# A top-k selection by repeated maxima becomes a search for each row's 256th score by sign sums

**Profiler page.** The page is one execution under the profiler, slowest core; times in us unless marked ns, Lnnn a source line. Parts: engine busy times, 40 slices in busy tenths (PEclk is TensorE's granted clock), DMA queues, the critical chain, the costliest instruction groups (busy, mean ns, idle before and its releaser), DMA issues.

```text
span 3660.7 us, 30796 instructions
## 1 busy us (share of the span) xinstructions
PE 3472.7 (95%) x12466; PEld 1829.2 (50%) x12466; DVE 1710.2 (47%) x2758; ACT 826.3 (23%) x1726; POOL 70.4 (2%) x91
## 2 busy tenths in 40 slices
PE   7999999999999999999689999899999999999998
PEld 3556554655456445443354655574444444444443
DVE  2156191123156442236978788542224655153433
ACT  4244112002244020112234422431111000000001
POOL 0000000010000001000000000000000000000000
PEclk9999999999999999999899999999999999999999
DMA  5100121130000101110000001211000111111111
GB/s 212 51 2 12 67 76 66 46 118 32 26 1 14 37 26 58 40 38 35 29 24 29 24 29 35 75 58 46 29 18 29 46 46 44 36 46 40 41 40 63
DMA packets 49898, 163.68 MB, mean 45 GB/s; under 512 B 5296, under 2 KB 8624, under 8 KB 49085
## 3 DMA queue, kind: packets, MB, share of 16 engines
q1 hardware_dynamic: 44890, 145.82, 11.4%
q10 hardware_dynamic: 4868, 15.91, 1.3%
HBM read 157.46 MB, written 11.32 MB: 46 GB/s over the span
## 4 chain that ended last, share of the span: by engine, by line
PE 83%; DVE 13%; ACT 2%; issue 1%; SPq 1%; DMA 0%; POOL 0%; DVEq 0%; ACTq 0%; POOLq 0%
PE ps L477 42%; PE ps L1078 14%; PE ps L848 4%; PE ps L568 4%; DVE sb L2006 3%; DVE sb L2004 3%; PE ps L591 2%; PE ps L747 2%; PE ps L580 2%; PE ps L859 1%; PE ps L937 1%; PE ps L926 1%; DVE sb L1763 1%; PE ps L954 1%; DVE sb L2060 1%
## 5 line engine op out<-in xcount | busy, mean ns | idle before, releaser
L477 PE MATMUL ps<-sb 128*128 128x512 f32 (+1 forms) x3856 | 1568.5, 568 | 13.5 <-ACT sb L1402 6.7
L477 PEld LDWEIGHTS ps<-sb 128*128 128x128 f32 x3856 | 733.7, 191 | 840.2 <-issue 820.3
L1137 ACT ACTIVATE sb<-ps 128x512 f32<-128x512 f32 (+11 forms) x706 | 350.4, 512 | 1654.2 <-PE ps L477 542.5
L1078 PE MATMUL ps<-sb 128*128 128x512 f32 x1232 | 529.9, 592 | 2.9 <-DVE sb L2249 2.9
L1078 PEld LDWEIGHTS ps<-sb 128*128 128x128 f32 x1232 | 233.9, 190 | 298.2 <-issue 292.7
L848 PE MATMUL ps<-sb 128*128 128x512 f32 x512 | 237.4, 612 | 0.0
L1179 ACT ACTIVATE sb<-sb 128x512 f32<-128x512 f32 x128 | 76.0, 612 | 479.5 <-DVE sb L1965 157.6
L2004 DVE MAX8 sb<-sb 128x8 f32<-128x384 f32 (+5 forms) x192 | 171.8, 895 | 4.8
L2006 DVE MATCH_REPLACE8 sb<-sb 128x384 f32<-128x384 f32 (+5 forms) x192 | 168.2, 876 | 0.0
L1899 DVE SCALAR_TENSOR_TENSOR sb<-sb 128x1310 f32<-128x1310 f32 (+1 forms) x120 | 161.7, 1430 | 0.0
L568 PE MATMUL ps<-sb 96*128 96x512 f32 (+1 forms) x400 | 155.3, 523 | 5.2 <-ACT sb L1311 4.5
(11 more groups left out here) (191 smaller groups left out, 2818.6 us busy)
## 6 DMA issues: line engine op xcount, KB each, us to landing
sb<-in_w_in SPq DMA_DIRECT2D x73, 512.0 KB, 3.3
sb<-in_w_ada SPq DMA_DIRECT2D x48, 512.0 KB, 4.6
sb<-in_w_up SPq DMA_DIRECT2D x44, 512.0 KB, 3.3
sb<-in_w_down SPq DMA_DIRECT2D x24, 384.0 KB, 3.0
sb<-in_w_out SPq DMA_DIRECT2D x16, 512.0 KB, 3.2
sb<-in_w_mkv SPq DMA_DIRECT2D x16, 512.0 KB, 3.3
rows_dram<-vec_dram ACTq DMA_DIRECT2D x1, 6906.0 KB
sb<-rows_dram ACTq DMA_DIRECT2D x6, 1024.0 KB, 4.9
```

Of the source, the lines that this page charges most:

```text
L477: ins = mm(ps[:, 0:tn], w[:, k, :], src(k, t0, tn), start=(k == 0), stop=(k == nk - 1))
L1078: ins = mm(ps[:, 0:512], stationary(k), moving(k), start=(first and k == 0), stop=(k == 3), skip_group_check=not first)
L1137: return act(out, in_, func, scale=scale)
```

**Old kernel.**

| what | value |
| --- | --- |
| median of 3 runs | 3664.09 us (3663.83 to 3664.47) |
| the profiled execution | 3662.92 us, span 3660.7 us |
| TensorE busy | 3472.7 us, 95% of the span |
| VectorE busy | 1710.2 us, 47% |
| ScalarE busy | 826.3 us, 23% |
| chain that ended last | PE 83%, DVE 13%, ACT 2% |
| selection's first and last maximum start at | 1674.8 and 2306.5 us |
| PE ps L937 waited for DVE sb L2076 | 41.2 us in 15 waits, longest 16.7 us |
| ACT sb L1137 waited for DVE sb L2031 | 63.3 us in 22 waits |

**Task.**

```python
logits = einsum('bqhd,bkd->bqhk', iqb, ik) * (IDX_DIM ** -0.5)          # 8 index heads
score = einsum('bqhk,bqh->bqk', relu(logits), iwb)
score = where(kpos <= qpos, score, NEG)                                 # causal
_, idx = lax.top_k(score, topk)                                         # topk = 256
...
s = einsum('bqhd,bqkhd->bhqk', qb, ks) * scale + bias                   # only the selected keys
p = softmax(s)
```

**Modification.** The rounds of maxima go. Each row's 256th largest score is searched for instead in 33 passes. In a pass ScalarE takes the sign of (score x sense + bound) over the row and sums it; VectorE compares the sum with a goal and moves the bound: first the sign of the value, then its power of two (8 passes), then its 23 bits. The query tiles 2 to 5 ("low") are searched in steps 0 to 32, tiles 6 and 7 ("high") in steps 23 to 55. Then, tile by tile (after steps 34, 36, 38, 40, 57 and 59), VectorE counts the scores at and above the bound found, picks among equal ones by a running count, and writes the mask. VectorE also takes over from ScalarE the eviction of the first four turned tiles of a step's first map.

```diff
+SEARCHED = {"low": (2, 3, 4, 5), "high": (6, 7)}
+SEARCH_AT = {"low": 0, "high": 23}
+PASSES = 33
+RANKED_AT = {34: 2, 36: 3, 38: 4, 40: 5, 57: 6, 59: 7}
...
 def turned2(n, m):                                   # ScalarE
...
     for g in groups_of(t):
-        w = min(4, t + 1 - g)
...
+        if g or m:
+            w = min(4, t + 1 - g)
...
+def count_signs(group, n, tiles):                    # ScalarE
+    i = n - SEARCH_AT[group]
+    if not 0 <= i < PASSES:
+        return
+    for t in tiles:
+        j, x = t - 2, sel(t)
+        out = signs_out[t % 2][:, 0:(t + 1) * P]
...
+            e.wait_ge(*at(("bound", group, i)))
+            ins = act(out, x, ACT.Sign, bias=bound[:, j:j + 1], scale=sense[:, j:j + 1],
+                      accum_out=tally[:, j:j + 1])
+        ins.then_inc(*e.step(("counted", group, i, t)))
...
     if n < STEPS2:
         weigh(n, 0)
+    count_signs("low", n, (2, 3))
...
     if n < STEPS2:
         weigh(n, 1)
+    count_signs("low", n, (4, 5))
+    count_signs("high", n, (6, 7))
...
-def top_k():                                         # VectorE
-    for t in range(2, QT):
-        e.wait_ge(*at(("causal", t)))
-        for r in range(TOPK // 8):
-            v.max(top8, sel(t)).then_inc(*e.step(("top8", t, r)))
-            e.wait_ge(*at(("top8", t, r)))
-            v.match_replace(sel(t), top8, sel(t), TAKEN).then_inc(*e.step(("taken", t, r)))
-            e.wait_ge(*at(("taken", t, r)))
-            yield (t + 1) * P
...
+def narrow(group, n):                                # VectorE
...
+    for t in tiles:
+        e.wait_ge(*at(("counted", group, i, t)))
...
+    v.tensor_tensor(met[:, g], tally[:, g], goal[:, g], ALU.is_ge).then_inc(*e.step(("met", group, i)))
+    e.wait_ge(*at(("met", group, i)))
+    v.tensor_tensor(met[:, g], met[:, g], bound[:, g], ALU.mult).then_inc(*e.step(("kept", group, i)))
+    e.wait_ge(*at(("kept", group, i)))
+    v.tensor_tensor(found[:, g], found[:, g], met[:, g], ALU.min).then_inc(*e.step(("found", group, i)))
+    e.wait_ge(*at(("found", group, i)))
...
+        ins = stt(out=bound[:, g], in0=power[:, g], scalar=2.0 ** (8 - i), in1=found[:, g], op0=ALU.mult, op1=ALU.add)
...
+def keep_ranked(n):                                  # VectorE
...
+    for name, total, compare in (("at least", at_least, ALU.is_ge), ("beyond", beyond, ALU.is_gt)):
+        for p, (a, w) in enumerate(parts):           # parts of at most 256 columns
...
+            v.tensor_scalar(equal[:, 0:w], x[:, a:a + w], above[:, j:j + 1], total if p else 0.0, compare, ALU.add,
+                            accum_out=total).then_inc(*e.step((name, t, p)))
...
+    for p, (a, w) in enumerate(parts):
+        count = prefix[p % 2][:, 0:w]
+        v.tensor_scalar(equal[:, 0:w], x[:, a:a + w], rank_value, None, ALU.is_equal).then_inc(*e.step(("equal", t, p)))
...
+        v.tensor_tensor_scan(count, equal[:, 0:w], equal[:, 0:w], prefix[(p - 1) % 2][:, 255:256] if p else 0.0,
+                             ALU.add, ALU.max).then_inc(*e.step(("prefix", t, p)))
...
+        stt(out=equal[:, 0:w], in0=count, scalar=rank_left, in1=equal[:, 0:w], op0=ALU.is_le, op1=ALU.mult).then_inc(
...
+        stt(out=x[:, a:a + w], in0=x[:, a:a + w], scalar=rank_value, in1=equal[:, 0:w], op0=ALU.is_gt, op1=ALU.add).then_inc(
...
+    v.tensor_scalar(x, x, 1.0, -8 * NEG, ALU.subtract, ALU.mult).then_inc(*e.step(("sel", t)))
...
     for t, i in INDEX_STEPS:
...
-                for _ in range(min(t - 2, 2)):
-                    columns[0] += next(rounds)
...
+def turned(n):                                       # VectorE
+    w = min(4, step2(n)[1] + 1)
+    e.wait_ge(*at(("turned2", n, 0, 0)))
+    e.wait_ge(*at(("pv2", n - 1 if n >= 32 else n - 2) if n >= 2 else None))
+    v.tensor_copy(turned_to(n, 0)[:, 0:w, :], psum.at(("pT2", n, 0, 0))[:, 0:w * P].rearrange(
+        "p (a b) -> p a b", b=P)).then_inc(*e.step(("pT2 ev", n, 0, 0)))
...
 for n in range(STEPS2 + 1):
     if n < STEPS2:
         scored(n, 0)
+    narrow("low", n - 1)
+    if n >= 1:
+        turned(n - 1)
     if n < STEPS2:
         scored(n, 1)
-    if n < 48:
-        select((pace[n] + (pace[n - 1] if n else first)) / 2)
+    narrow("high", n - 1)
...
-    if n < 48:
-        select(pace[n])
-    if n == 47:
-        for _ in rounds:
-            pass
...
+    keep_ranked(n)
     if 1 <= n <= 32:
         divide(n - 1)
```

More of the change, by code:

```diff
@@ L18 @@
 F32 = mybir.dt.float32
+I8 = mybir.dt.int8
 P = 128
@@ L36 @@
 NEG = -1e30
-TAKEN = -3e38
 TOPK = 256
@@ L381, in program @@
     unread = view(AM0, P)
+    signs_out = [view(KB0 + 2048 + 256 * i, 256).bitcast(I8) for i in range(2)]
+    equal, prefix = view(KB0 + 2560, 256), [view(CD0, 256), view(RR0 + N, 256)]
+    bound, found, power, tally, goal, met, sense, above, below, gap = [small[:, 128 + 6 * i:134 + 6 * i] for i in range(10)]
+    at_least, beyond, is_above, rank_value, rank_left = [small[:, 188 + i:189 + i] for i in range(5)]
     iq, ik, ir = view(IQ0, 4, N), view(IK0, N), view(IR0, 2, N)
     iw, table = small[:, 64:128], small[0:33, 128:140]
-    lam_in, neg_lam, subln8, top8 = view(PT20, 4, 64), small[:, 40:41], small[:, 41:42], small[:, 48:56]
+    lam_in, neg_lam, subln8 = view(PT20, 4, 64), small[:, 40:41], small[:, 41:42]
     qm, km, vm, mem = view(QM0, KD, N), view(KM0, KD, 256), view(VM0, 2, N), view(MEM0, KD, 256)
@@ L1541, in turned2 @@
             for g in groups_of(t):
-                w = min(4, t + 1 - g)
[L1543 to L1546, removed]
+                if g or m:
+                    w = min(4, t + 1 - g)
+                    e.wait_ge(*at(("turned2", n, m, g)))
+                    e.wait_ge(*at(("pv2", n - 1 if n >= 32 else n - 2) if n >= 2 else None))
+                    copy(turned_to(n, m)[:, g:g + w, :], psum.at(("pT2", n, m, g))[:, 0:w * P].rearrange(
+                        "p (a b) -> p a b", b=P)).then_inc(*e.step(("pT2 ev", n, m, g)))
         def weigh(n, m):
@@ L1580, in back @@
                 ACT.Copy, scale=subln8).then_inc(*e.step(("y2", br, t)))
+        unread_signs = {}
+        def count_signs(group, n, tiles):
[5 more added lines that the diff above has]
+                out = signs_out[t % 2][:, 0:(t + 1) * P]
+                e.wait_ge(*at(unread_signs.get(t % 2)))
+                unread_signs[t % 2] = ("counted", group, i, t)
+                if i == 0:
+                    e.wait_ge(*at(("causal", t)))
+                    ins = act(out, x, ACT.Sign, accum_out=tally[:, j:j + 1])
+                else:
+                    e.wait_ge(*at(("bound", group, i)))
+                    ins = act(out, x, ACT.Sign, bias=bound[:, j:j + 1], scale=sense[:, j:j + 1],
+                              accum_out=tally[:, j:j + 1])
+                ins.then_inc(*e.step(("counted", group, i, t)))
         e.wait_ge(*at(("weighted", 47)))
@@ L1998, in vector_program @@
         v.tensor_scalar(subln8, vec("subln"), 1.0 - LAM_INIT, None, ALU.mult).then_inc(*e.step("subln8"))
-        def top_k():
-            for t in range(2, QT):
-                e.wait_ge(*at(("causal", t)))
-                for r in range(TOPK // 8):
-                    v.max(top8, sel(t)).then_inc(*e.step(("top8", t, r)))
-                    e.wait_ge(*at(("top8", t, r)))
-                    v.match_replace(sel(t), top8, sel(t), TAKEN).then_inc(*e.step(("taken", t, r)))
-                    e.wait_ge(*at(("taken", t, r)))
-                    yield (t + 1) * P
-                v.tensor_scalar(sel(t), sel(t), TAKEN / 2, 8 * NEG, ALU.is_gt, ALU.mult).then_inc(*e.step(("sel", t)))
-                e.wait_ge(*at(("sel", t)))
@@ L2012, in vector_program @@
-        rounds = top_k()
+        def narrow(group, n):
+            i = n - SEARCH_AT[group]
+            if not 0 <= i < PASSES:
+                return
+            tiles = SEARCHED[group]
+            g = slice(tiles[0] - 2, tiles[-1] - 1)
+            for t in tiles:
+                e.wait_ge(*at(("counted", group, i, t)))
+            if i == 0:
+                for t in tiles:
+                    j, w = t - 2, (t + 1) * P
+                    v.tensor_scalar(met[:, j:j + 1], tally[:, j:j + 1], float(2 * TOPK - w), None, ALU.is_ge).then_inc(
+                        *e.step(("met", group, 0, t)))
+                for t in tiles:
+                    j, w = t - 2, (t + 1) * P
+                    e.wait_ge(*at(("met", group, 0, t)))
+                    v.tensor_scalar(sense[:, j:j + 1], met[:, j:j + 1], 2.0, -1.0, ALU.mult, ALU.add).then_inc(*e.step())
+                    v.tensor_scalar(goal[:, j:j + 1], met[:, j:j + 1], float(4 * TOPK - 2 * w - 2), float(w - 2 * TOPK + 2),
+                                    ALU.mult, ALU.add).then_inc(*e.step(("goal", group, t)))
+                v.memset(found[:, g], 0.0).then_inc(*e.step(("found", group, 0)))
+                v.memset(bound[:, g], -2.0 ** -126).then_inc(*e.step(("bound", group, 1)))
+                return
+            if i == 1:
```

(78 more changed lines are left out.)

**Outcome.** New time over old: 0.9959, so close to no change.

The changed kernel takes 3650.43 us (median of 6 runs, 3649.82 to 3651.31) where the kernel before, timed beside it, takes 3665.26 us (3663.83 to 3668.95). The ratio is 0.9959, 95% interval 0.9946 to 0.9971: some 15 us, or 0.4%, faster. The span of the profiled execution falls from 3660.7 to 3648.9 us.

A forecast was written before the change was run, and what follows sets the result against it. VectorE was taken to hold TensorE up from the index scores to the third branch's end, TensorE to set the time elsewhere. 3664 - 40 (idle time and clock) + 20 (net loss in attention steps) = 3644 us, range 3610 to 3682.

The forecast's parts named there:

- The gain: From index scores to the third branch's end: 35 of 42.7 us TensorE idle time back, about 5 us from the clock.
- the prediction's clause that only idle time can be won: Outside the part where VectorE holds TensorE up, TensorE sets the time, so only its idle time can be won: 42.7 us.
- the moved eviction: Evictions of turned tiles added to VectorE, estimated at 35 us of its work.
- The step that failed: Final ranking on VectorE: some 40 us of work, in blocks of 5 to 10 us, costing 15 us of TensorE idle.
- The loop through the sign sums: Attention steps, short rows and steps 23 to 32: signs, root, division, scores, exponential in a loop; 40 us of TensorE idle.
- The prediction's way to the other side: Loop costs 3 us in each of steps 0 to 32, about 100 us; kernel near 3700 us; chance of slower 0.20.
- two places where ScalarE becomes the limit: Attention steps: short rows with low group alone, about 3.9 us of signs a step; steps 23 to 32, both groups, 6.4.
- Two prices: Over the whole search: ScalarE's sign sums 212 us for 33 passes, VectorE's bound steps some 50 us.

**Why the prediction came near, and which of its terms did not.**

The prediction was 3644 us and the kernel took 3650.4, where the kernel before takes 3665.3. The direction and nearly the size came out, but partly by luck. The prediction won 40 us in the index scores and the steps right behind them and lost 20 us net in the later attention steps. In the traces the index scores and steps 0 to 2 got 51.0 us shorter, and steps 3 to 62 got 37 us longer: two misses, of 11 and 17 us, on opposite sides.

The kernel before with its rounds of maxima left out selects nothing and takes 3572.2 us; it shows what each stretch of steps takes without any selection. Against it the changed kernel is 5.9 us longer in steps 0 to 15, 24.5 in 16 to 31, 16.0 in 32 to 47, 7.5 in 48 to 56 and 24.4 in 57 to 62.

**The gain was sized too small.** The prediction gave 35 us of TensorE's idle time and 5 us of clock back in this first stretch. The index scores got 31.8 us shorter (152.3 to 120.5) and steps 0 to 2 19.2 (36.0 to 16.8). The first line is the kernel before from the index scores to the end of step 2, the second its step 1 alone, the third the changed kernel's index scores to step 2 (stretch, length, busy us and instructions of PE, PEld, DVE, ACT and POOL, granted clock, DMA share, GB/s):

```profile
1654.50:1842.80 188.30, 147.21 (x469) 72.16 (x468) 158.45 (x309) 48.32 (x86) 1.77 (x6) 0.91 0.09 30
1810.80:1838.20 27.40, 10.67 (x25) 4.84 (x24) 22.96 (x49) 3.80 (x11) 0.29 (x1) 0.63 0.11 39
1656.70:1794.00 137.30, 136.91 (x467) 67.71 (x467) 48.97 (x89) 54.88 (x102) 1.76 (x6) 1.00 0.12 42
```

TensorE's idle time fell from 41.1 to 0.4 us. The other 10.3 us are work that took less time, with a granted clock of 1.00 instead of 0.91, so the prediction's clause that only idle time can be won fell short. Step 1 shows it: before, TensorE stood idle for 16.7 us in it, the granted clock over the step was 0.63 and the step took 27.4 us; after the change it takes 8.2. That the rounds of maxima are what held TensorE up was right, and is shown: without them the kernel before takes 3572.2 us instead of 3663.6, and its index scores the same 120.5 us as in the changed kernel. That the moved eviction has no part in the gain is shown too: with all evictions back on ScalarE the index scores stay at 120.5 us and steps 0 to 15 at 133.0 instead of 132.4.

**The step that failed is the ranking.** The prediction spoke of blocks of 5 to 10 us that cost 15 us of idle time. In the trace the six blocks, one for each query tile from 2 to 7, last 6.6, 7.5, 10.1, 11.0, 13.6 and 14.6 us (64.5 us of VectorE's work by their lines, where 40 were estimated, without a row behind the figure). The two shortest cost nothing; the four others cost 37.3 us, 16.0 in steps 32 to 47 and 21.3 in 57 to 62, as the kernel with the ranking's exact part left out showed (3615.0 us). This is the main cause why 223 us off VectorE became only some 15 us: VectorE works in a fixed order, the next step's scores and evictions stand behind the block, and TensorE runs out of work: in step 58 it fell idle 8.1 us after the block began. In steps 32 to 47 it isn't the amount: the same ranking cut into pieces of 0.9 to 2.9 us adds nothing to them (192.7 us, as without any selection). In steps 57 to 62 some 8 of the 21.3 us stay, and the kernel takes 3621.7 us.

These stalls cost more than their idle time. Of the 37.3 us, 28.2 are TensorE's idle time and 9.1 are work that took longer, at a granted clock of 0.97 and 0.88 in the two stretches where it is 1.00 and 0.97 without the ranking. After the stall of 8.1 us in step 58, 16 matmuls took 5.44 us, where 16 of the same shape took 3.62 ahead of it. The Trainium skill, page "TensorE: Matmul & The Clock Gate", section "What's actually happening", says that the gate passes half or all of the clock's pulses by how busy the engine has been, that is 1.2 or 2.4 GHz. The trace of the changed kernel agrees, with a granted clock of 0.50 over step 51 and 1.00 in the index scores.

**The loop through the sign sums was the right mechanism, and too large in size.** The prediction estimated 40 us of idle time from a chain of sign sums, root of the head, division, scores and exponential, in steps where rows are short and in steps 23 to 32, where both groups of tiles are searched. TensorE's idle time is 4.8 us in steps 0 to 15 and 17.4 in 16 to 31, 22 us in all; against the kernel before without its rounds these stages are 5.9 and 24.5 us longer, 30.4 in all. The prediction's way to the other side, 3 us lost in each of steps 0 to 32 and 100 us in all, did not come. That the order makes most of the loss is shown: with the sums of tiles 4 to 7 behind the root in steps 24 to 32 the time of steps 16 to 31 falls from 154.7 to 141.5 us and the kernel to 3634.0 us. Where rows are short and only the low group (tiles 2 to 5) is searched, in steps 0 to 7 and 16 to 22, only 3.7 us were lost.

**A place was missed.** The prediction named two places where ScalarE becomes the limit. The search of the high group (tiles 6 and 7) lasts until step 55, and steps 48 to 53 are among the shortest (2 to 8 us in the kernel before). 2.7 us of sums a step make steps 48 to 56 8.3 us longer: with the high group's sums left out after their first pass they took 53.5 instead of 61.8 us, and the whole kernel, which also gains in steps 16 to 31, 3625.6 us.

**The moved eviction was counted as work, not as a place in line.** Its 37.4 us on VectorE (35 were estimated) do no harm in steps 0 to 31, but behind a ranking block the turned tiles wait too: TensorE waited 24.1 us in 3 waits for it there. With all evictions back on ScalarE the kernel took 3642.9 us, a gain that the overlapping intervals of the two ratios leave likely only, and in its trace steps 57 to 62 were 7.5 us shorter.

**Two prices held.** ScalarE's sign sums took 221 us for 212 estimated, VectorE's bound steps 47 for 50. Between the changed kernel and the kernel before without any selection lie 78 us. Leaving out the ranking brings 35 of them and leaving out the high group's sums 25; if the two add up, 18 are left, among them the low group's sums, which were not tried by themselves. Nor were the ranking in pieces and the sums behind the root tried together.

**What to carry to other kernels.**

Work that is taken off a busy engine is worth what TensorE lost by it, idle time and clock, stage by stage. What is put back must be measured against the slack of the one step in which it stands, not against the engine's average share. Here blocks of up to 7.5 us cost nothing and four of 10.1 to 14.6 us cost 37.3 us: a block that is longer than the slack stalls what stands behind it in the engine's order. Cutting the ranking into pieces and spreading them won 29 us by placement alone. The same goes for a small result that another engine waits for: putting it ahead of bulk work in the line, not behind it, won 13 us of one stage.

**What was not expected of the hardware.**

A sign sum with a scale and a bias of its own for each row takes 1230 ns for 1024 columns, while the first pass, without them, takes 1041 ns; at 384 columns it is 698 against 507 ns. So the two per-row operands cost some 190 ns an instruction at either width, about 36 us over 192 sums. The Trainium skill, page "ScalarE: Activation LUTs", section "What ACT_TABLE_LOAD costs", says that each such operand adds about 93 ns. Twice that agrees with the 189 and 191 ns seen here.

The running count is the dearest single instruction on a part of 256 columns in a ranking block: 727 ns on average, and 483 for 128 columns, that is 1.9 ns for each further column, where the two-operand steps beside it take 485 and 352 ns, 1.04 ns a column. The Trainium skill, page "DVE: opcode table, instruction layouts, handler registers and perf-mode slots", section "6. Datapath and trigger behaviour", says that the scan's program runs at half throughput. These numbers agree nearly, with 1.8 times as long a column.
